# Stick-breaking attention: the causal mask on TensorE, the weights' product on VectorE, and the copies of keys and values on ScalarE

**Profiler page.** The page is one execution under the profiler, slowest core; times in us unless marked ns, Lnnn a source line. Parts: engine busy times, 40 slices in busy tenths (PEclk is TensorE's granted clock), DMA queues, the critical chain, the costliest instruction groups (busy, mean ns, idle before and its releaser), DMA issues.

```text
span 3090.5 us, 35458 instructions
## 1 busy us (share of the span) xinstructions
PE 2951.2 (95%) x14760; PEld 2460.0 (80%) x14760; DVE 907.9 (29%) x1436; ACT 727.0 (24%) x1438; POOL 1706.4 (55%) x1433
## 2 busy tenths in 40 slices
PE   8988999999999989999999999899999998999998
PEld 7776878888888658788888887788888886788887
DVE  3745303211025473032110221732110237521102
ACT  2225313101024363231010221442100133321001
POOL 5830471666656514716666566536666565466663
PEclk9998999999999999999999999999999998899999
DMA  4321331333223202413222333003222231032222
GB/s 146 113 102 35 99 135 39 112 101 101 96 82 116 69 15 100 132 42 109 96 96 96 95 104 96 1 15 123 95 96 96 96 103 55 20 118 96 96 96 82
DMA packets 184548, 271.20 MB, mean 88 GB/s; under 512 B 6708, under 2 KB 145972, under 8 KB 184388
## 3 DMA queue, kind: packets, MB, share of 16 engines
q1 hardware_dynamic: 174240, 243.28, 24.0%
q10 hardware_dynamic: 10148, 25.66, 2.4%
HBM read 266.79 MB, written 2.13 MB: 87 GB/s over the span
## 4 chain that ended last, share of the span: by engine, by line
PE 79%; DVE 8%; POOL 5%; ACT 3%; DMA 3%; issue 1%; ACTq 0%; DVEq 0%; POOLq 0%
PE PS L480 23%; PE PS L482 23%; PE PS L481 23%; POOL wlo L2230 4%; PE PS L834 3%; PE PS L567 2%; PE PS L820 1%; DVE a_qk L1223 1%; DVE nmx L1543 1%; PE PS L975 1%; PE PS L1420 1%; ACT whi L606 1%; PE PS L1916 0%; DMA raw<-mem_wkv 0%; DVE d_a L1537 0%
## 5 line engine op out<-in xcount | busy, mean ns | idle before, releaser
L2230 POOL TENSOR_TENSOR wlo<-raw,whi 128x512 fp32r<-128x512 f32 x920 | 1194.9, 1331 | 509.6 <-ACT whi L606 509.6
L480 PE MATMUL PS<-xT_hi,whi 128*128 128x512 f32 (+1 forms) x2304 | 850.1, 369 | 20.5 <-POOL wlo L2230 20.2
L482 PE MATMUL PS<-xT_hi,wlo 128*128 128x512 f32 (+1 forms) x2304 | 846.3, 367 | 0.0
L481 PE MATMUL PS<-xT_lo,whi 128*128 128x512 f32 (+1 forms) x2304 | 845.9, 367 | 0.0
L2223 POOL TENSOR_SCALAR whi<-raw 128x1024 fp32r<-128x1024 f32 x388 | 414.9, 1088 | 691.4 <-DMA raw<-ffn_w 227.2
L480 PEld LDWEIGHTS PS<-xT_hi,whi 128*128 128x128 f32 x2304 | 438.3, 190 | 95.3 <-POOL wlo L2230 13.3
L481 PEld LDWEIGHTS PS<-xT_lo,whi 128*128 128x128 f32 x2304 | 438.6, 190 | 70.7 <-issue 1.0
L482 PEld LDWEIGHTS PS<-xT_hi,wlo 128*128 128x128 f32 x2304 | 438.5, 190 | 70.2
L1018 DVE TENSOR_TENSOR htmp<-sil,PS 128x512 f32<-128x512 f32 x88 | 56.5, 683 | 804.4 <-ACT sil L1003 804.4
L480 PE MATMUL PS<-whi,h_hi 128*128 128x512 f32 x704 | 274.9, 391 | 1.9 <-POOL wlo L2230 1.9
L482 PE MATMUL PS<-whi,h_lo 128*128 128x512 f32 x704 | 274.0, 389 | 0.0
(11 more groups left out here) (355 smaller groups left out, 3154.2 us busy)
## 6 DMA issues: line engine op xcount, KB each, us to landing
raw<-ffn_w SPq DMA_DIRECT2D x66, 1024.0 KB, 5.1
raw<-ffn_w_gu SPq DMA_DIRECT2D x44, 1024.0 KB, 5.0
raw<-ffn_w_down SPq DMA_DIRECT2D x22, 1024.0 KB, 5.0
raw<-mem_wkv SPq DMA_DIRECT2D x16, 1024.0 KB, 5.3
raw<-even_w_in SPq DMA_DIRECT2D x14, 1024.0 KB, 5.2
raw<-ev_w_in SPq DMA_DIRECT2D x14, 1024.0 KB, 5.3
raw<-odd_w_in SPq DMA_DIRECT2D x12, 1024.0 KB, 5.1
raw<-od_w_in SPq DMA_DIRECT2D x10, 1024.0 KB, 5.1
```

The lines of the kernel that those rows point to most:

```text
L480: pe.matmul(o, lhs[0], rhs[0], start=start, stop=False, skip_group_check=True)
L481: pe.matmul(o, lhs[0], rhs[1], start=False, stop=False, skip_group_check=True)
L482: return pe.matmul(o, lhs[1], rhs[0], start=False, stop=stop, skip_group_check=True)
L2230: m = pool.tensor_tensor(wlo[b][:, cs], raw[b][:, cs], whi[b][:, cs].bitcast(F32), ALU.subtract)
```

**Timings so far.**

| | before |
|---|---|
| median of 3 runs | 3089.56 us (3088.67 to 3089.89) |
| the profiled execution: its time / its span | 3092.29 / 3090.5 us |
| busy: PE, PEld, DVE, ACT, POOL | 2951.2, 2460.0, 907.9, 727.0, 1706.4 us |
| granted TensorE clock, mean | 0.977 |
| chain that ended last, by engine | PE 79%, DVE 8%, POOL 5%, ACT 3%, DMA 3% |
| last copy of keys, on the chain of waits | 2567.59 to 2568.80 us |
| last copies of values, end of projections | from 2592.58 us |
| unit loop of this stage: first scores, last row store | 2595.26 us, 2663.43 us |

**Reference program.**

```python
def stick_breaking_attention(q, k, v):
    ...
    for blk in range(S // Q_BLOCK):            # 4 blocks of 128 queries
        q0, q1 = blk * Q_BLOCK, (blk + 1) * Q_BLOCK
        z = jnp.einsum('bqhd,bkhd->bhqk', q[:, q0:q1], k[:, :q1]).astype(jnp.float32) * scale
        mask = kpos < qpos
        log_one_minus = jnp.where(mask, jax.nn.log_sigmoid(-z), 0.0)
        suffix = lax.cumsum(log_one_minus, axis=3, reverse=True) - log_one_minus
        w = jnp.where(mask, jnp.exp(jax.nn.log_sigmoid(z) + suffix), 0.0)
        outs.append(jnp.einsum('bhqk,bkhd->bqhd', w.astype(v.dtype), v[:, :q1]))
    ...

proj = x @ od_w_in[o]                          # xr, gr, q, k, v: 512 columns each
yc = rg_lru_branch(xr, gr, ...)
yd = stick_breaking_attention(qd, kd, vd)
mix = jnp.concatenate([yc, yd], axis=-1) @ od_w_out[o]
```

**Patch.** The mask (strictly causal) is added to the scores in PSUM by a product of the identity with a table of 0 and -1e30, two such products for each pair of units. VectorE no longer multiplies by a 0/1 mask, and its scan takes zeros in place of a mask row. The weights' product moves from GpSimd to VectorE, right behind the scan. The two sigmoids get four buffers each in place of two. Keys and values are copied out of PSUM by ScalarE; its four square roots are issued behind the last key copy. A sigmoid on one element is issued ahead of the phase's end. GpSimd cuts the four LRU rows at once after the first scan, not one after every eighth unit.

```diff
-for _name, _n in (... ("strict", 128), ...
+for _name, _n in (... ("lt", 128), ...
-                        + ... t_jobs("T", W, 1536, 512, "dve", "k") + r_jobs("R", W, 2048, 512, "dve", "v"))
+                        + ... t_jobs("T", W, 1536, 512, "act", "k") + r_jobs("R", W, 2048, 512, "act", "v"))
...
 # ScalarE
+                    if j.name == "v":
+                        for t in range(NT):
+                            m = act.activation(s_v[:, t, :], PS[:, 2 * j.slot[t // 2] + t % 2, :], ACT.Copy)
+                        return m
+                        elif j.name == "k":
+                            m = act.activation(s_kT[:, i, :], src, ACT.Copy)
...
                     i = jobs.index(j) - 2
-                    if i < 0:
+                    if i == 5:
+                        for n in range(4):
+                            act.wait_ge(G["lru_squared"], n + 1)
+                            act.activation(l_t[:, n, :], l_t[:, n, :], ACT.Sqrt).then_inc(G["lru_factor"], 1)
+                    if not 0 <= i < 4:
                         return
...
+                act.activation(scol[0:1, 63:64], one_col[0:1, 0:1], ACT.Sigmoid)
                 phase_end(act, "act")
...
-                    if u >= 2:
-                        act.wait_ge(G["sb_weights"], u - 1)
-                    act.activation(s_pos[:, u % 2, 0:n], PS[:, A.ps(u), 0:n], ACT.Sigmoid)
-                    act.activation(s_neg[:, u % 2, 0:n], PS[:, A.ps(u), 0:n], ACT.Sigmoid, scale=-1.0)\
+                    if u >= 4:
+                        act.wait_ge(G["sb_weights"], u - 3)
+                    act.activation(s_pos[:, u % 4, 0:n], PS[:, A.ps(u), 0:n], ACT.Sigmoid)
+                    act.activation(s_neg[:, u % 4, 0:n], PS[:, A.ps(u), 0:n], ACT.Sigmoid, scale=-1.0)\
                         .then_inc(exp_done, 1)
...
 # VectorE: the copies of keys and values (evac) are gone
                 def stat(u):
-                    dve.tensor_tensor(q_, q_, pcol("strict"), ALU.mult)
-                    if u >= 2:
-                        dve.wait_ge(G["sb_weights"], u - 1)
-                    dve.tensor_tensor_scan(c[:, S - n:S][:, ::-1], s_neg[:, u % 2, 0:n][:, ::-1],
-                                           s_mask[:, S - n:S][:, ::-1], 1.0, ALU.mult, ALU.max).then_inc(stat_ready, 1)
+                    dve.tensor_tensor_scan(c[:, S - n:S][:, ::-1], s_neg[:, u % 4, 0:n][:, ::-1],
+                                           s_zero[:, 0:n], 1.0, ALU.mult, ALU.max).then_inc(stat_ready, 1)
+                    dve.wait_ge(stat_ready, A.u0 + u + 1)
+                    if u >= 3:
+                        dve.wait_ge(pt_psum, A.u0 + u - 2)
+                    dve.tensor_tensor(s_p[:, u % 3, 0:n], s_pos[:, u % 4, 0:n], c[:, S - n + 1:S + 1], ALU.mult)\
+                        .then_inc(G["sb_weights"], 1)
...
 # GpSimd
-                for u in range(A.n):
-                    pool.wait_ge(stat_ready, A.u0 + u + 1)
-                    ...
-                    pool.tensor_tensor(s_p[:, u % 3, 0:n], s_pos[:, u % 2, 0:n], s_c[:, u % 2, S - n + 1:S + 1], ALU.mult)\
-                        .then_inc(G["sb_weights"], 1)
-                    if u % 8 == 3:
-                        i = u // 8
-                        ... (cut of LRU row i into xT_hi, xT_lo)
+                pool.wait_ge(stat_ready, A.u0 + 1)
+                for i in range(4):
+                    ... (cut of LRU row i into xT_hi, xT_lo)
...
 # TensorE
-                    return [pe.matmul(PS[:, bank, 0:128 * (t + 1)], ..., start=True, stop=True, ...)]
+                    pe.matmul(PS[:, bank, 0:128 * (t + 1)], ..., start=True, stop=False, ...)
+                    if h % 2 == 0:
+                        return []
+                    other = A.ps(u - 1)
+                    return [pe.matmul(PS[:, b, chunk(t)], ident, pcol("lt"), start=False, stop=True, skip_group_check=True)
+                            for b in (other, bank)]
```

More of the change, by code:

```diff
@@ L45 @@
 _at = 0
-for _name, _n in (("ident", 128), ("ge", 128), ("le", 128), ("strict", 128), ("gate_b", 1), ("conv_w", 40),
+for _name, _n in (("ident", 128), ("ge", 128), ("le", 128), ("lt", 128), ("gate_b", 1), ("conv_w", 40),
                   ("subln_g", 1), ("lam", 256), ("fox_b", 1), ("hgrn_lb", 12), ("norm_g", 128),
@@ L250, in build @@
         s_qT = w("s_qT", [P, 4, S])
-        s_pad = w("s_pad", [P, 4, S])
+        s_neg = w("s_neg", [P, 4, 512])
         s_kT = w("s_kT", [P, 4, S])
@@ L264, in build @@
         w = Area("W", 4 * (8 + 4 + 4 + 4) * S)
-        s_pos = w("s_pos", [P, 2, 512])
-        s_neg = w("s_neg", [P, 2, 512])
+        s_pos = w("s_pos", [P, 4, 512])
         s_c = w("s_c", [P, 2, 513])
@@ L269, in build @@
         s_pt = w("s_pt", [P, 2, 512])
-        s_mask = w("s_mask", [P, 512])
+        s_zero = w("s_zero", [P, 512])
         assert w.off <= 4 * (8 + 4 + 4 + 4 + 4 + 4 + 4 + 2) * S
@@ L433, in build @@
                 jobs = (t_jobs("T", W, 0, 512, "act", "x") + t_jobs("T", W, 512, 512, "act", "g")
-                        + t_jobs("T", W, 1024, 512, "act", "q") + t_jobs("T", W, 1536, 512, "dve", "k")
-                        + r_jobs("R", W, 2048, 512, "dve", "v"))
+                        + t_jobs("T", W, 1024, 512, "act", "q") + t_jobs("T", W, 1536, 512, "act", "k")
+                        + r_jobs("R", W, 2048, 512, "act", "v"))
                 dn = a["od_w_out_2"]
@@ L2034, in gates @@
                             .then_inc(G["lru_powers"], 1)
-                    for i in range(4):
-                        act.wait_ge(G["lru_squared"], i + 1)
-                        act.activation(l_t[:, i, :], l_t[:, i, :], ACT.Sqrt).then_inc(G["lru_factor"], 1)
                 evacuations(act, "act", jobs, evac, gates)
+                act.activation(scol[0:1, 63:64], one_col[0:1, 0:1], ACT.Sigmoid)
                 phase_end(act, "act")
@@ L2079, in dve @@
                     step(dve.tensor_tensor(l_i[:, i, :], l_i[:, i, :], l_xc[:, i, :], ALU.mult))
[L2081 to L2089, removed]
                 for i in range(4):
-                    if i == 2:
-                        evacuations(dve, "dve", jobs[7:8], evac)
                     dve.wait_ge(G["lru_powers"], i + 1)
@@ L2105, in dve @@
                     dve.tensor_tensor(r, r, l_g[:, i, :], ALU.mult).then_inc(G["lru_h"], 1)
-                evacuations(dve, "dve", jobs[8:], evac)
                 phase_end(dve, "dve")
-                dve.memset(s_mask[:, 0:S - 128], 0.0)
-                dve.memset(s_c[:, :, S:S + 1], 1.0)
-                step(dve.tensor_scalar(s_mask[:, S - 128:S], pcol("strict"), -1.0, 1.0, ALU.mult, ALU.add))
+                dve.memset(s_zero[:, :], 0.0)
+                step(dve.memset(s_c[:, :, S:S + 1], 1.0))
                 def stat(u):
                     n = 128 * A.nk(u)
-                    c, q_ = s_c[:, u % 2, :], s_pos[:, u % 2, n - 128:n]
+                    c = s_c[:, u % 2, :]
                     dve.wait_ge(exp_done, A.u0 + u + 1)
-                    dve.tensor_tensor(q_, q_, pcol("strict"), ALU.mult)
-                    if u >= 2:
-                        dve.wait_ge(G["sb_weights"], u - 1)
-                    dve.tensor_tensor_scan(c[:, S - n:S][:, ::-1], s_neg[:, u % 2, 0:n][:, ::-1],
-                                           s_mask[:, S - n:S][:, ::-1], 1.0, ALU.mult, ALU.max).then_inc(stat_ready, 1)
+                    dve.tensor_tensor_scan(c[:, S - n:S][:, ::-1], s_neg[:, u % 4, 0:n][:, ::-1],
[5 more added lines that the diff above has]
+                        .then_inc(G["sb_weights"], 1)
                 def store(g, bank):
@@ L2131, in pool @@
             def pool(pool):
-                for u in range(A.n):
-                    n = 128 * A.nk(u)
-                    pool.wait_ge(stat_ready, A.u0 + u + 1)
-                    if u >= 3:
-                        pool.wait_ge(pt_psum, A.u0 + u - 2)
-                    pool.tensor_tensor(s_p[:, u % 3, 0:n], s_pos[:, u % 2, 0:n], s_c[:, u % 2, S - n + 1:S + 1], ALU.mult)\
-                        .then_inc(G["sb_weights"], 1)
-                    if u % 8 == 3:
-                        i = u // 8
[L2144 to L2147, removed]
+                pool.wait_ge(stat_ready, A.u0 + 1)
+                for i in range(4):
+                    pool.tensor_scalar(xT_hi[:, i, :], l_r[:, i, :], 1.0, 1.0, ALU.mult, ALU.mult).then_inc(G["lru_cut"], 1)
+                    pool.wait_ge(G["lru_cut"], 2 * i + 1)
+                    pool.tensor_tensor(xT_lo[:, i, :], l_r[:, i, :], xT_hi[:, i, :].bitcast(F32), ALU.subtract)\
+                        .then_inc(G["lru_cut"], 1)
             def pe(pe):
@@ L2171, in scores @@
                     half = slice(64 * (h % 2), 64 * (h % 2) + 64)
-                    return [pe.matmul(PS[:, bank, 0:128 * (t + 1)], s_qT[half, h // 2, chunk(t)],
-                                      s_kT[half, h // 2, 0:128 * (t + 1)], start=True, stop=True, skip_group_check=True)]
```

(6 more changed lines are left out.)

**Effect.** The kernel needs nearly the same time, 0.31% less.

| | before | after |
|---|---|---|
| median | 3093.69 us (3085.46 to 3100.76, 20 runs) | 3083.80 us (3078.17 to 3089.34, 20 runs) |
| ratio of the two | | 0.9969, 95% interval 0.9961 to 0.9976 |
| the profiled execution: its time / its span | 3092.29 / 3090.5 us | 3081.12 / 3079.3 us |
| granted TensorE clock, mean | 0.977 | 0.982 |
| first key copy to first value copy | 2555.5 to 2592.6: 37.1 us | 2554.9 to 2589.0: 34.1 us |

The change made the program 0.31% faster, about 9.6 us. Over all runs the kernel before has a median 4.1 us above that of its first three runs, so the ratio is what to go by: 0.9969 of 3089.56 us is 3080 us. The two traces differ by 10.6 us from the first key copy to the program's end: 8.8 us of it lie in the stretch up to the last row store, 1.3 us between that store and the output projection.

The account below looks back on a forecast made before the run. No engine alone bounds the loop: TensorE at half clock first, later the ring of sigmoid, mask, scan and GpSimd product. 3089.6 less 12 (loop) and 1.5 (key copy) gives 3076 us, 8 times in 10 between 3069 and 3083.

Parts of the forecast that it names:

- GpSimd now ends early: Unit loop: with GpSimd finishing early, VectorE's sum falls from near 56 us to about 46 us, leaving TensorE the bound.
- TensorE at half clock at first, costing about 5 us: Start of the unit loop: after an idle stretch TensorE runs some 20 us at half clock, which costs about 5 us.
- The loop of TensorE is then that of the forgetting attention: Unit loop: with 64 more mask matmuls TensorE runs exactly the forgetting attention's loop, about 49 us at full clock.
- Two sigmoid buffers wait for that product: Later unit loop before the change: sigmoid, mask, scan and GpSimd product set the pace, because two sigmoid buffers wait for GpSimd's product.
- The key copy, worth 1.5 us: Before the loop: the second key copy, held behind VectorE's reciprocals, idles TensorE 2.7 us; ScalarE copies at once, saving 1.5 us.
- The table load: The sigmoid's table load only moves; no gain was counted for it.
- The strongest way to the other side: Unit loop: TensorE, burdened with mask products, stays at half clock throughout, about 73 us, program 3093 us; chance of slower 0.03.

**Why the prediction was right in its direction and wrong in its size.**

**The main cause of the measured 9.6 us.** The attention loop was bound by VectorE and by what it waits for, and the change relieves both (before, GpSimd's product of the weights alone made up 15.8% of the loop's chain of waits): the loop went from 68.1 to 61.3 us, the stretch from the first key copy to the last row store from 107.9 to 99.1 us. Two parts of the change are needed together. With the mask put back on VectorE the loop took 70.3 us and the program was as slow as before (ratio 0.9999, interval 0.9987 to 1.0010). VectorE's sum in the loop was then 64.4 us, 9.0 more than in the changed kernel, and the loop 9.0 us longer; the half clock at its start also lasted 17 us longer, and its share of the 9.0 us wasn't isolated. With the weights' product put back on GpSimd, and the cuts of the LRU rows spread over the loop again as before, the loop took 65.7 us (ratio 0.9983); with the cuts spread in the same way and the product on VectorE it took 62.2 us. The 3.5 us between these two traces are the product's move, less what the clock gave: it was back after 17 us in the first and after 6 us in the second. Moving the product to VectorE shortens its scans, since GpSimd no longer reads beside them: 1219 ns for 512 columns in place of 1712, and 1752 ns with the product back on GpSimd. Moving the mask off VectorE makes room for that product.

**Forecast: faster, at 3076 us, between 3069 and 3083. Measured: 3083.8 us, faster, but outside the range.** Of the miss, about 4 us are no fault of the argument: the kernel before measured 3093.7 us over all its runs, not 3089.6. The other 4 us are: 13.5 us were forecast, 9.6 were measured. Even that is partly luck: the sum came as near as it did because some terms erred the other way. In the traces the change brought 10.6 us from the first key copy to the program's end. The loop brought 6.8, not 12, and the key copy 3.0, not 1.5; the scores started 1.0 us later after the first value copy; and 1.3 us came from the transposes behind the loop, for which the forecast had no term: they took 1.94 us at full clock, where the kernel before ran them at half clock in 3.65 us. The other 0.5 us aren't placed. With the ratio as measured and the 3089.6 us that the forecast started from, the time would have been 3080 us, inside the range: what carried it outside is that starting value, but the sum was wrong all the same.

**The step that failed: "GpSimd now ends early", so VectorE's work falls to about 46 us and the loop to about 56.** GpSimd does end early, but only by packing its four row cuts and the next panel's cut into 15.4 us without a pause, from 2.5 to 18 us into the loop, mostly beside the smallest units. There VectorE's scans of 128 columns took 994 ns and its products 1050 ns on average; undisturbed they take 422 and 292. VectorE's sum in the loop, by its groups and four row stores, was 55.4 us (30.9 of scans, 21.8 of products, 2.7 of stores), not 46. With GpSimd silent in the loop (its row cuts reduced to one column, that part left out, and the panel's cut put behind the last scan) the sum was 44.7 us and the loop 56.7 us. So the terms for the undisturbed loop held in their sum, and the collision was the missing one: 10.7 us of VectorE's time, 4.6 us of loop. That run took away both kinds of GpSimd's work at once, so the share of each isn't known. The same run rules out that half clock alone made those units slow: the clock was 0.52 there too, and TensorE did 67 matmuls in the first 16 us in place of 56. The half clock is the next bound, though: with GpSimd silent, TensorE's matmuls paced the first 16 us by themselves, which is why less than half of VectorE's gain reached the loop.

The Trainium skill, "SBUF — State Buffer", section "Who interferes with whom", says that a VectorE instruction with two SBUF inputs and a GpSimd instruction that reads SBUF shut each other out, whichever starts second waiting for the first to finish. The timeline agrees but for 0.14 us: a product that takes 0.29 us alone took 1.21 us and ended 0.15 us after the GpSimd subtraction of 1.28 us that had started before it, where a wait to that subtraction's end would have put it at 0.29 us.

**TensorE at half clock at first, costing about 5 us.** The clock was 0.53 for the first 16 us and 0.66 for the next 13, so it was back 24 us after the loop's start, not after the "some 20 us" of the forecast. Where TensorE had gaps in its first 16 us, it mostly came back later: with GpSimd silent, TensorE was busy 15.71 of the first 16 us and was granted 0.94 in the next 13 us; with the mask on VectorE it was busy 8.15 and then 13.26 of 16 us and was granted 0.52 and 0.50. That VectorE's stalls may cost clock in this way was not in the forecast. But these traces don't show it as the cause: with the cuts spread, TensorE was as full from the start (6.97 of its first 7 us) as with GpSimd silent, and its clock was back after 6 us and not 17; and with the mask on VectorE TensorE was full from 20 us on and stayed at half clock for over 20 us more.

**The loop of TensorE is then that of the forgetting attention.** From 2621 on this held: TensorE was busy 13.00 of 13 and 15.75 of 16 us at full clock. VectorE, with 15.02 of the last 16 us, is as near to its limit. Over the whole loop the starts of the scores spanned 51.7 us, not the 41.1 of the forgetting attention, as the slow first units lie in them.

**"Two sigmoid buffers wait for that product".** In the kernel before they did: ScalarE stood idle for 11.1 us in the loop until GpSimd's product was done. But with two buffers in the changed kernel the loop took 61.4 us and the program the same ratio of 0.9969. The product's move ended that wait, not the buffers.

**The key copy, worth 1.5 us.** It was mis-sized, in the useful direction: the projections between the first key copy and the first value copy took 34.1 us in place of 37.1, that is 3.0 us, as the idle stretch shrank and the low clock after it went away with it. With the copies, square roots and early table load alone, the stretch was 2.9 us shorter (105.0 us), the program by 1.9 us (ratio 0.9994, interval 0.9982 to 1.0005, so the times alone don't show a gain). The table load was rightly taken as moved: TensorE now waits for it ahead of the scores, and with the copies alone the first sigmoid came 2.8 us after the last value copy, before 2.7.

**The strongest way to the other side, TensorE at half clock for the whole loop, did not come**: it had the full clock from 2621 on. The mask on VectorE came nearest to it, at 70.3 us, with half clock for its first 41 us, and that without the mask products on TensorE.

**What to carry to other kernels.**

When an operation leaves GpSimd for VectorE, ask where GpSimd's remaining work slides to: it may land at once, beside VectorE's shortest operations, and stretch each of them to its own length. A longer busy time on TensorE can be free where VectorE paces a loop: here 14.9 us of mask products on TensorE replaced 12.7 us on VectorE, and the loop was 9.0 us shorter, how much of it through the clock isn't known. Spreading the disturbing work isn't a cure in itself: placed partly on the last and largest units it held VectorE for about as long (53.1 us in place of 55.4), left TensorE idle before the next projection, and the program gave back between 1.3 us (by the trace) and 5 us (by the times) of its gain.

**What the runs showed of the hardware.**

- A scan whose both inputs are in SBUF took 422 ns for 128 columns and 1219 ns for 512 undisturbed, 2.1 ns more for each column; a product of two SBUF tiles took 292 and 692 ns, 1.0 ns for each column. Beside GpSimd subtractions of 1.3 us the same product of 128 columns took up to 1.21 us. Beside VectorE's scans and products of 512 columns such a subtraction took up to 2.26 us.
- The length of the half-clock stretch differed between kernels that begin the same loop after the same idle time of 3.7 us: the clock was back after 17 us with TensorE busy 15.71 of the first 16 us, after 24 us with 13.11, but in one trace already after 6 us, with 6.97 of the first 7 us busy. How full TensorE was doesn't settle it.
